# Eight tokens of the PEER experts move from the dense path to a gathered half group

## The edit

Tokens 152 to 159 are gathered for the values as well as for the scores, as a group of half size (8 tokens, 16 partitions each, 8 gathers) ahead of the six full groups. The dense tokens are 152 in both passes. The gate matrix, its batches (38 for 40) and the value matmuls shrink to 152 tokens; the mixing of activations into the gates is removed. The value gathers are 104 for 96 in a layer, and seven groups are summed, transposed and added where there were six. The gates of the gathered tokens are fetched back from DRAM with two DMAs for one.

```diff
-ROW_TOKENS = 96
+ROW_TOKENS = 104
 TD = T - ROW_TOKENS
 GTOK = P // PH
...
-TS = TD - MIXED
-SGROUPS = RGROUPS + 1
-ROWS = RGROUPS * TOPK
-SROWS = MTOPK + ROWS
+HTOK = GTOK // 2
+HTOPK = TOPK // 2
+HSLOTS = NSEL // HTOPK
+FULL_TOKENS = ROW_TOKENS - HTOK
+SGROUPS = 1 + FULL_TOKENS // GTOK
+SROWS = ROWS = HTOPK + (SGROUPS - 1) * TOPK
...
-                                last = mm(ps[:, x * TS:(x + 1) * TS], w[:, k, c:c + P], HT[:, k, 0:TS],
+                                last = mm(ps[:, x * TD:(x + 1) * TD], w[:, k, c:c + P], HT[:, k, 0:TD],
                                           k == 0, k == KC - 1)
...
-                        if 2 * q + a == SPREAD_MIXED:
-                            mixed_weights()
...
-                            row_values(RGROUPS - 1)
+                            row_values(SGROUPS - 1)
...
-                due = [(g + 1) * XQ // RGROUPS + 2 for g in range(RGROUPS - 1)]
+                due = [group_rows(g)[1] * XQ // ROWS + 2 for g in range(SGROUPS - 1)]
...
-                    i = 2 * pairs_before(n) if n < FIRST_MIXED else 0
+                    i = 2 * pairs_before(n)
...
-                        act.wait_ge(s("gate_moved"), layer * 32 + 16)
-                        row_activations(0)
+                        act.wait_ge(s("gate_moved"), layer * 48 + 16)
...
-                for g in range(1, SGROUPS):
+                for g in range(SGROUPS):
                     row_activations(g)
...
-                def row_sums(first, count):
-
-                    for n in range(first, first + count):
-                        g, m = n // TOPK, SROWS + n
+                def row_sums(g):
+
+                    first, end = group_rows(g)
+                    for n in range(first, end):
+                        m = SROWS + n
...
+                    pool.dma_start(dst[:, 0:HTOPK], bounce[0:HTOK].rearrange("t (j k) -> (t j) k", k=HTOPK)
+                                   ).then_inc(s(name), 16)
...
-                        n = m if m < SROWS else m - SROWS + MTOPK
+                        n = m % SROWS
...
-                            pool.wait_ge(s("v_used"), since("v_used") + (m - SROWS - VALUE_LEAD) // (ROWS // XQ) + 1)
+                            pool.wait_ge(s("v_used"), since("v_used") + (m - SROWS - VALUE_LEAD) * XQ // ROWS + 1)
```

More of the change, by code:

```diff
@@ L79 @@
 GBATCHES = TD // BATCH
-FIRST_MIXED = TS // BATCH
 ARENA = 46152
@@ L86 @@
 DOTS_BEFORE, DOTS_NUM, DOTS_DEN = 24, 41, 20
-SPREAD_MIXED, SET_MIXED = 24, 25
 EXP_AFTER, SELECT_AFTER = 20, 22
@@ L93, in group_of, with group_tokens @@
 def group_of(row):
-    return 0 if row < MTOPK else 1 + (row - MTOPK) // TOPK
+    return 0 if row < HTOPK else 1 + (row - HTOPK) // TOPK
 def group_rows(g):
-    return (0, MTOPK) if g == 0 else (MTOPK + (g - 1) * TOPK, MTOPK + g * TOPK)
+    return (0, HTOPK) if g == 0 else (HTOPK + (g - 1) * TOPK, HTOPK + g * TOPK)
+def group_tokens(g):
+    return (TD, TD + HTOK) if g == 0 else (TD + HTOK + (g - 1) * GTOK, TD + HTOK + g * GTOK)
 def dots_done(tile):
@@ L126 @@
 COUNTS.update(sbk_ready=3, columns_in=16, layer_params_in=16, keys_in=16, l_squared=8, l_added=6, l_normed=4, x_weighted=KC, z_weighted=KC, mq_scaled=6, column_ready=2, l_inverse=2, sb_exp=3,
-              idx_ready=4, idx_picked=1, chooser=2, replicated=SGROUPS, row_product=POOL_ROWS, row_summed=POOL_ROWS, searching=POOL_ROWS // 2, v_used=XQ - 1, row_acts=SGROUPS, mixed_acts=1, mixed_set=1,
-              acts_in=sum(gated_before(m) > 0 for m in range(PAIRS_U)), yp_ready=RGROUPS,
+              idx_ready=4, idx_picked=1, chooser=2, replicated=SGROUPS, row_product=POOL_ROWS, row_summed=POOL_ROWS, searching=POOL_ROWS // 2, v_used=XQ - 1, row_acts=SGROUPS,
+              acts_in=sum(gated_before(m) > 0 for m in range(PAIRS_U)), yp_ready=SGROUPS,
               rows_used=SROWS + ROWS - POOL_ROWS)
@@ L230, in build @@
         IOTA = const(P)
-        SELM = const(MIXED)
         OWN = const(PH)
-        OWNM = const(MSLOTS)
+        OWNM = const(HSLOTS)
         rstd = sb("rstd", [P, 2, T])
@@ L347, in build @@
         EG, ACTV, GG = small[:, 0:SROWS], small[:, SROWS:2 * SROWS], small[:, 2 * SROWS:2 * SROWS + ROWS]
-        MIXROW = EQ[:, 0, 0:P]
         steps_act, steps_dve = sem("steps_act"), sem("steps_dve")
@@ L364, in build @@
             "y2_rooted", "y2_ready", "best_sub", "best_exp", "idx_ready", "row_product", "row_summed", "searching", "onehot_raw", "idx_picked", "chooser", "replicated", "gate_ready", "gate_moved",
-            "onehot", "g_stored", "w_first", "acts_in", "v_used", "row_acts", "mixed_acts", "mixed_set", "yp_ready",
+            "onehot", "g_stored", "w_first", "acts_in", "v_used", "row_acts", "yp_ready",
             "rows_used")
@@ L1088, in selections @@
                         transposes(f"sel{b}", [x[:, own] for x in (BI, BJ, GATE)], banks=UPPER)
[L1090 to L1094, removed]
                 def gate_tiles(n):
@@ L1487, in expert_activations @@
                 def expert_activations(m):
-                    ps = bank(f"u{m}")[:, 0:2 * TS].rearrange("p (i t) -> p i t", i=2)
-                    done = min(gated_before(m) * BATCH, TS)
+                    ps = bank(f"u{m}")[:, 0:2 * TD].rearrange("p (i t) -> p i t", i=2)
+                    done = min(gated_before(m) * BATCH, TD)
                     jobs.wait_full(act, f"u{m}")
@@ L1493, in expert_activations @@
                         last = act.activation(ps[:, :, 0:done], ps[:, :, 0:done], ACT.Gelu_apprx_tanh)
-                    if done < TS:
-                        last = act.activation(WA[:, 2 * m:2 * m + 2, done:TS], ps[:, :, done:TS],
+                    if done < TD:
+                        last = act.activation(WA[:, 2 * m:2 * m + 2, done:TD], ps[:, :, done:TD],
                                               ACT.Gelu_apprx_tanh)
@@ L1499, in gate_onehots @@
                 def gate_onehots(n):
-                    if n == FIRST_MIXED:
-                        act.wait_ge(s("mixed_set"), since("mixed_set") + 1)
                     act.wait_ge(s("onehot_raw"), since("onehot_raw") + n + 1)
@@ L1521, in replicate @@
                     if g == 2:
-                        act.wait_ge(s("row_summed"), since("row_summed") + MTOPK)
+                        act.wait_ge(s("row_summed"), since("row_summed") + HTOPK)
                     if g > 2:
                         act.wait_ge(s("rows_used"), since("rows_used") + group_rows(g - 2)[1] - POOL_ROWS)
-                    first, count, fold = (TS, MIXED, MSLOTS) if g == 0 else (TD + (g - 1) * GTOK, GTOK, PH)
-                    own = HT[:, :, first:first + count]
+                    first, end = group_tokens(g)
+                    count = end - first
+                    fold = P // count
+                    own = HT[:, :, first:end]
                     act.activation(XNG[:, g % 2, :].rearrange("p (c t h) -> p c t h", c=KC, h=fold), bc(own.unsqueeze(3), P, KC, count, fold),
@@ L2315, in gate_first @@
                     dve.wait_ge(s("g_stored"), since("g_stored") + n + 1)
-                    if n >= FIRST_MIXED:
-                        dve.sem_inc(free(f"g{n}"), 1)
-                        return
                     m = pairs_before(n)
@@ L2330, in gate_second @@
                 def gate_second(m):
-                    done = min(gated_before(m) * BATCH, TS)
+                    done = min(gated_before(m) * BATCH, TD)
                     dve.wait_ge(s("acts_in"), since("acts_in") + m - FIRST_GATED)
                     dve.wait_ge(s("g_stored"), since("g_stored") + gated_before(m))
-                    ps = reading(f"u{m}")[:, 0:2 * TS].rearrange("p (i t) -> p i t", i=2)
+                    ps = reading(f"u{m}")[:, 0:2 * TD].rearrange("p (i t) -> p i t", i=2)
                     w = WA[:, 2 * m:2 * m + 2, 0:done]
                     dve.tensor_tensor(w, ps[:, :, 0:done], w, ALU.mult).then_inc(free(f"u{m}"), 1)
-                def row_sums(first, count):
-                    for n in range(first, first + count):
-                        g, m = n // TOPK, SROWS + n
+                def row_sums(g):
+                    first, end = group_rows(g)
+                    for n in range(first, end):
+                        m = SROWS + n
                         j = m % RING
-                        y, w = YP[g % 4], ACTV[:, MTOPK + n:MTOPK + n + 1]
-                        if n % TOPK == 0 and g >= 4:
+                        y, w = YP[g % 4], ACTV[:, n:n + 1]
+                        if n == first and g >= 4:
                             jobs.wait_full(dve, f"rv{g - 4}1")
                         dve.wait_ge(gathered[j], layer * slot_uses(j) + (m // RING + 1) * 16)
-                        if n % TOPK == 0:
+                        if n == first:
                             dve.tensor_scalar(y, GR[j], w, None, ALU.mult).then_inc(s("rows_used"), 1)
@@ L2352, in row_sums @@
                         dve.wait_ge(s("rows_used"), since("rows_used") + m + 1 - POOL_ROWS)
-                        if n % TOPK == TOPK - 1:
```

(51 more changed lines are left out.)

## What the kernel has to compute

```python
idx = jnp.take_along_axis(cand_i, best_p, axis=-1)
gate = jax.nn.softmax(best_s, axis=-1)
...
    act = jnp.einsum('td,thkd->thk', xb.astype(jnp.float32), u_tab[ib].astype(jnp.float32))
    wgt = jax.nn.gelu(act) * gb
    return jnp.einsum('thk,thkd->td', wgt, v_tab[ib].astype(jnp.float32))
```

## Where the time went without the edit

| | before |
|---|---|
| median of three runs | 2133.78 us |
| profiled execution | 2131.36 us, span 2129.5 us |
| TensorE matmul busy | 2090.3 us (98%) |
| VectorE busy | 1288.8 us (61%) |
| ScalarE busy | 493.0 us (23%) |
| GpSimd busy | 590.4 us (28%) |
| DMA, mean over the span | 292 GB/s, 622.14 MB |
| granted TensorE clock | 0.998 |
| chain that ended last | PE 85%, DMA 8%, VectorE 5% |

### Its profile

One profiled execution on the slowest core, in us unless ns is written; L12 is line 12 of the kernel. 1 busy time (PEld: TensorE's weight loads), 2 busy tenths in 40 slices (PEclk: granted clock), 3 DMA queues, 4 the chain that ended last, 5 costly groups with the idle time before them and its releaser, 6 DMA issues.

```text
span 2129.5 us, 33283 instructions
## 1 busy us (share of the span) xinstructions
PE 2090.3 (98%) x13742; PEld 1896.8 (89%) x13742; DVE 1288.8 (61%) x2576; ACT 493.0 (23%) x1132; POOL 590.4 (28%) x460
## 2 busy tenths in 40 slices
PE   9998999999999999999999999999999999999998
PEld 6476788887679999999999998579999999999998
DVE  3876312125547997898444445655997889544444
ACT  4115300002431344443000002341234544100000
POOL 0000000000000475555333331000175555433332
PEclk9999999999999999999999999999999999999999
DMA  9641334344333899999999996323799999999996
GB/s 391 263 158 40 139 119 165 132 161 174 138 116 142 312 391 398 414 396 414 409 409 409 408 408 259 135 100 119 257 393 391 407 397 416 408 409 408 407 409 264
DMA packets 115858, 622.14 MB, mean 292 GB/s; under 512 B 10490, under 2 KB 12026, under 8 KB 97019
## 3 DMA queue, kind: packets, MB, share of 16 engines
q1 hardware_dynamic: 57690, 407.97, 48.6%
q0 software_dynamic: 57728, 209.94, 25.0%
q10 hardware_dynamic: 288, 2.10, 0.3%
HBM read 618.82 MB, written 1.15 MB: 291 GB/s over the span
## 4 chain that ended last, share of the span: by engine, by line
PE 85%; DMA 8%; DVE 5%; ACT 1%; issue 1%; POOL 1%; SPq 0%; ACTq 0%; DVEq 0%; POOLq 0%
PE psum L466 83%; DMA arena<-in_peer_v 6%; PE psum L526 2%; DMA arena<-in_peer_u,small 1%; DMA arena<-in_w_mod 1%; DVE arena L2236 1%; DVE arena L2234 0%; DVE arena L1832 0%; DVE arena L2268 0%; POOL arena L2546 0%; DVE arena L2271 0%; PE psum L586 0%; DVE arena L2263 0%; DVE arena L2239 0%; ACT arena L1166 0%
## 5 line engine op out<-in xcount | busy, mean ns | idle before, releaser
L466 PE MATMUL psum<-arena 128*128 128x160 f32 (+6 forms) x6902 | 982.1, 304 | 16.8 <-DMA arena<-in_peer_v 9.2
L466 PEld LDWEIGHTS psum<-arena 128*128 128x128 f32 (+2 forms) x6902 | 918.4, 190 | 63.0 <-issue 27.6
L466 PE MATMUL psum<-HT,arena 128*128 128x152 f32 (+1 forms) x5472 | 844.6, 314 | 3.7 <-ACT HT L1330 3.2
L466 PEld LDWEIGHTS psum<-HT,arena 128*128 128x128 f32 x5472 | 793.6, 190 | 41.2 <-issue 5.7
L2351 DVE SCALAR_TENSOR_TENSOR arena<-arena,small 128x1024 f32<-128x1024 f32 x180 | 231.2, 1284 | 298.9 <-DMA arena<-in_peer_v,small 298.9
L2516 POOL DMA_INDIRECT arena<-in_peer_u,small x208 | 270.7, 1301 | 321.0 <-DVE small L2299 155.3
L2516 POOL DMA_INDIRECT arena<-in_peer_v,small x192 | 216.3, 1126 | 359.1 <-PE psum L466 258.9
L2527 POOL TENSOR_TENSOR arena<-arena 128x512 f32<-128x512 f32 x12 | 15.4, 1287 | 725.0 <-ACT arena L1362 724.7
L2299 DVE CUSTOM_DVE_ANT_0 arena<-arena 128x1024 f32<-128x1024 f32 x176 | 208.0, 1220 | 9.6 <-DMA arena<-in_peer_u,small 4.3
L466 PE MATMUL psum<-arena,HT 128*128 128x384 f32 (+3 forms) x544 | 193.1, 511 | 0.5 <-DVE HT L1968 0.5
L466 PEld LDWEIGHTS psum<-arena,HT 128*128 128x128 f32 x544 | 102.8, 191 | 81.3 <-issue 32.3
(11 more groups left out here) (261 smaller groups left out, 1152.7 us busy)
## 6 DMA issues: line engine op xcount, KB each, us to landing
arena<-in_peer_ut SPq DMA_DIRECT2D x64, 2048.0 KB, 10.2
arena<-in_peer_v SPq DMA_DIRECT2D x64, 2048.0 KB, 17.8
arena<-in_w_in SPq DMA_DIRECT2D x16, 1536.0 KB, 6.5
arena<-in_w_up SPq DMA_DIRECT2D x11, 2048.0 KB, 7.8
arena<-in_peer_wq SPq DMA_DIRECT2D x10, 2048.0 KB, 7.2
arena<-in_w_mod SPq DMA_DIRECT2D x6, 2048.0 KB, 13.0
arena<-in_w_out SPq DMA_DIRECT2D x6, 2048.0 KB, 7.5
arena<-in_w_down SPq DMA_DIRECT2D x11, 1024.0 KB, 4.9
```

The costliest lines, as they stand in the source:

```text
L466: return pe.matmul(o, a, b, start=start, stop=stop, skip_group_check=True)
```

## Measured

About level: a run takes 0.47% more time than it did.

The kernel after the change takes 2143.95 us (median of six runs, 2139.59 to 2148.18), against 2133.53 us for the kernel before in its six runs. The ratio is 1.0047, with a 95% interval of 1.0033 to 1.006: slower by half a per cent.

A forecast was written before the change was run, and what follows sets the result against it. The value pass was to turn from balanced to DMA-bound: 6 to 10 us more a layer, less 2 to 4 us from the score pass, likeliest +9 us over two layers, giving 2143 us, range 2126 to 2156.

The forecast's parts named there:

- The main cause: Value pass: eight added peer_v gathers a layer, 0.52 MB each, turn it from balanced to DMA-bound, 297 us against some 291.
- The value pass's added time: Value pass: DMA time per tile goes from 9.0 to 9.3 us at 409 GB/s, costing 6 to 10 us more a layer.
- The score pass's gain: Score pass: two gate batches and the wait for mixed weights go, giving back 2 to 4 us a layer.
- The total: Both layers: value passes' cost less score passes' gain, +4 to +16 us, likeliest +9.
- almost balanced: Value pass before the change: TensorE with its transposes 9.1 us a tile against 9.0 us of DMA time.
- 16 transposes: Value pass: the seventh row group adds 16 transposes, 1.75 us at 0.88 us for eight.
- the 14 us of matmul that the change saves a layer: Value pass: 8 of 160 columns fewer take a matmul record from 138 to 131 ns, saving some 14 us over 2048 records.
- its 291 us for the pass before: Value pass before the change: taken as some 291 us, against 297 us when DMA-bound after it.
- The strongest way to the other side: Value pass: DMA reaches 418 GB/s, the pass keeps 291 us, score pass saves 4 us a layer: 2126 us; faster 0.18.

## Afterwards

### Why the prediction was right in its cause and its total, and where it was off

**The main cause: eight more gathers a layer in a pass that the DMA engines bind.** The prediction said so, and the runs show it. The value pass moves 409 GB/s before and after the change. In 200 us of it the weights fell from 46.82 to 45.06 MB and the gathers rose from 34.68 to 36.51 MB, so a weight tile took 9.31 us for 8.96, and the passes grew from 290.2 and 292.3 us to 298.9 and 299.0 us. With the new kernel kept and only eight gathers a layer left out, they were 290.6 and 289.2 us, and the kernel took 2121.1 us instead of 2144.0. Leaving out a gather takes away its issue together with its bytes; the two were not separated.

**The value pass's added time was forecast well.** It was forecast to go from 9.0 us of DMA time a tile to 9.3 us, and to cost 6 to 10 us more a layer. Measured: 8.96 and 9.31 us, +8.7 and +6.7 us. The time after was made from bytes per tile over the rate that the profile showed, and the rate did not move. The Trainium skill bears on that rate: "DMA: Bandwidth & Descriptors", in its section "Where 436 GB/s comes from", puts a ceiling of about 435 GB/s on the SBUF ports and about 358 GB/s on the HBM side of a core. Here 409 GB/s held for 200 us of reads from HBM, below the first and above the second; for this core running alone the measurement decides.

**The score pass's gain was right.** Forecast were 2 to 4 us a layer from two gate batches fewer and the wait for the mixed weights gone. Measured: 3.3 us in the first layer and 2.8 us in the second. In the second a wait of 1.4 us for ScalarE's one-hot rows came in place of the 2.2 us for the mixed weights.

**The total was right with its terms.** The two value passes and the two score passes make 15.4 - 6.1 = 9.3 us, with 0.9 us outside them 10.2; the forecast was +9 and the medians show +10.4. The profiled pair shows 14.4, because its second execution lost 4.2 us in its first 40 us, before any changed work.

**Wrong: which of two nearly equal engines was ahead before the change.** The prediction called the value pass almost balanced, with TensorE at 9.1 us a tile against 9.0 us of DMA time. Two of its numbers were off. It counted 16 transposes, 1.75 us, for a group of gathered tokens; a group has eight records, 0.88 us in all. And a matmul record of 160 columns takes 43.53 / 320 = 0.136 us in a long stretch, not 0.138. The pass before therefore needed 2048 x 0.136 + 6 x 0.88 = 284 us of TensorE, 8.9 us a tile, and took 290 to 292: the two were close, but the DMA engines were already the slower. With the traffic of before and 152 columns, the passes took 290.6 and 289.2 us, against 290.2 and 292.3 us with 160. So the 14 us of matmul that the change saves a layer bought next to nothing; TensorE spent them waiting for loads. In the changed kernel, running the value matmuls at 160 columns again made the passes 1 to 2 us longer, and running them at 128 columns made them 299.0 and 298.2 us. The sum still came out near, in part by luck: its 291 us for the pass before were TensorE's time, counted 7 us too high, and they happen to lie where the loads put the pass.

**The strongest way to the other side did not happen.** That was a faster kernel, at 2126 us, if the DMA engines reached 418 GB/s in the value pass. They held 409 GB/s there in the kernel before, in the kernel after, and to within 2 GB/s with narrower or wider matmuls or with eight gathers fewer.

**What would have made the change faster.** The changed kernel with eight value gathers a layer left out is 12 us faster than the kernel before; in its profiled execution the two score passes were 6.8 us shorter and the two value passes 2.7 us. With every second value gather left out, TensorE binds at 270.8 us a pass and the kernel takes 2082.2 us. Both leave out values that the reference needs; they show what the traffic costs, not a kernel to use.

### What to carry to other kernels

Where two engines are both near full, work out each one's time per tile: bytes over the rate that the trace shows at its plateau, and records times their pitch in a long unbroken stretch. Work that moves from the one that is not last to the one that is last can cost its full price and give next to nothing back. Here 8 tokens of 160 went from matmul columns that were cheap, under loads that had to be streamed anyway, to 4.2 MB of private table rows a layer: the two value passes grew by 15.4 us, and the 14 us of matmul saved in each were hardly seen in the time.

### What the runs showed of the hardware that was not expected

- A gather onto 118 of the 128 partitions cut its rows into small packets: those below 512 B rose from 1458 to 33413 in 200 us, a gather landed after 37.2 us instead of 10.8, and the kernel took 2573 us instead of 2144, with fewer bytes.
- A gather onto partitions 0 to 63 kept its 4 KB packets, and the whole traffic fell from 409 to 303 GB/s: a gathered byte took 53% more engine time (34.4% for 17.83 MB, against 45.9% for 36.51), and a weight byte, whose transfer was not changed, 27% more (67.9% for 42.62 MB, against 56.3% for 45.06). The Trainium skill, "SBUF — State Buffer", in the section "Door 1: The DMA port swizzle", says that partitions 0 to 63 reach only eight of the sixteen ports. By that rule each of those eight ports takes as many rows as it did under full gathers, which would explain why nothing was gained; the runs do not separate the ports, and the loss of 27 us against the full gathers is not explained by it. Part of the 27% may not come from the partitions: with every second gather left out whole, a weight byte took 12% more engine time as well (69.2% for 49.59 MB).
- The start of the kernel varies by several us between executions. The value pass of the first layer began at 1014.1 us in the changed kernel and at 1009.5 us in its copy with 128 value columns, which has the same work up to there; the first weight load took 15.5 us in the one and 14.3 us in the other, and the mean granted clock over the first 50 us was 0.90 and 0.97. Why the load took longer is not shown.
